# Reordering VectorE work around the SSD state operands in one layer step on eight cores

**Profile.** One profiled execution on the slowest core, in us unless ns is written; L12 is line 12 of the kernel. 1 busy time (PEld: TensorE's weight loads), 2 busy tenths in 40 slices (PEclk: granted clock), 3 DMA queues, 4 the chain that ended last, 5 costly groups with the idle time before them and its releaser, 6 DMA issues.

```text
span 516.4 us, 8640 instructions; the slowest of 8 cores (513.3 to 516.4 us)
## 1 busy us (share of the span) xinstructions
PE 486.4 (94%) x3667; PEld 466.8 (90%) x3667; DVE 227.1 (44%) x512; ACT 151.0 (29%) x301; POOL 54.5 (11%) x41
## 2 busy tenths in 40 slices
PE   3889999999999998969999999998999999999994
PEld 3789999999999998757789999997989999999994
DVE  2797974662841879065853012423242111111003
ACT  1893652340233004105645351213112000101000
POOL 0000000000000000040764560201020000000000
PEclk9999999999999999888999999999999999999998
DMA  8973605700500006003637474399999999992001
GB/s 219 321 234 101 190 4 173 234 1 1 143 1 0 1 2 187 2 2 123 226 123 254 155 198 174 92 304 347 308 335 330 337 324 339 338 331 81 2 1 46
DMA packets 25926, 84.99 MB, mean 165 GB/s; under 512 B 3328, under 2 KB 6432, under 8 KB 25248
## 3 DMA queue, kind: packets, MB, share of 16 engines
q1 hardware_dynamic: 25888, 84.44, 51.0%
HBM read 80.61 MB, written 3.83 MB: 164 GB/s over the span
## 4 chain that ended last, share of the span: by engine, by line
PE 81%; DVE 12%; DMA 2%; ACT 2%; issue 2%; SPq 1%; DVEq 0%; ACTq 0%
PE bank L1084 17%; PE bank L590 11%; PE bank L591 11%; PE bank L592 11%; PE bank L967 9%; PE bank L1100 8%; PE bank L614 3%; DMA X<-in_xT 2%; PE bank L821 2%; PE bank L767 2%; DVE acc L1566 1%; PE bank L842 1%; DVE KTl L1610 1%; DVE wl L290 1%; DVE N L1485 1%
## 5 line engine op out<-in xcount | busy, mean ns | idle before, releaser
L590 PE MATMUL bank<-N,wh 128*128 128x348 f32 (+1 forms) x232 | 76.5, 330 | 1.6 <-DVE N L1485 1.6
L592 PE MATMUL bank<-N,wl 128*128 128x348 f32 (+1 forms) x232 | 74.4, 321 | 0.0
L591 PE MATMUL bank<-N,wh 128*128 128x348 f32 (+1 forms) x232 | 74.4, 320 | 0.0
L1084 PE MATMUL bank<-Y,s 128*128 128x144 f32 x560 | 68.9, 286 | 0.0
L1084 PEld LDWEIGHTS bank<-Y,s 128*128 128x128 f32 x560 | 68.7, 190 | 0.0
L967 PE MATMUL bank<-Y,s 128*128 128x144 f32 x368 | 46.3, 286 | 0.5 <-ACT Y L1436 0.5
L967 PEld LDWEIGHTS bank<-Y,s 128*128 128x128 f32 x368 | 45.7, 190 | 0.8 <-issue 0.7
L590 PEld LDWEIGHTS bank<-N,wh 128*128 128x128 f32 x232 | 43.6, 188 | 2.2 <-DVE N L1485 1.8
L591 PEld LDWEIGHTS bank<-N,wh 128*128 128x128 f32 x232 | 43.6, 188 | 0.2
L592 PEld LDWEIGHTS bank<-N,wl 128*128 128x128 f32 x232 | 43.6, 188 | 0.0
L290 POOL TENSOR_TENSOR wl<-raw,wh 128x1024 fp32r<-128x1024 f32 x16 | 39.4, 2478 | 27.7 <-ACT wh L280 27.5
(11 more groups left out here) (349 smaller groups left out, 819.6 us busy)
## 6 DMA issues: line engine op xcount, KB each, us to landing
s<-in_wall SPq DMA_DIRECT2D x85, 512.0 KB, 17.7
raw<-in_wall SPq DMA_DIRECT2D x45, 512.0 KB, 9.9
X<-in_xT SPq DMA_DIRECT2D x2, 696.0 KB, 11.5
X<-in_xT SPq DMA_DIRECT2D x1, 1392.0 KB, 16.6
mr<-in_memT SPq DMA_DIRECT2D x1, 1024.0 KB, 6.4
mraw<-in_memT SPq DMA_DIRECT2D x2, 512.0 KB, 6.9
out_mk<-mk SPq DMA_DIRECT2D x1, 1024.0 KB, 6.3
ck<-in_cmk SPq DMA_DIRECT2D x1, 1024.0 KB, 11.9
```

What stands on the lines that cost most here:

```text
L590: mm(out, ah, bh, start=(i == 0), stop=False)
L591: mm(out, ah, bl, start=False, stop=False)
L592: m = mm(out, al, bh, start=False, stop=(i == last))
L1084: m = mm(B[2 * (f % 4) + q][:, 0:NO], late(n)[:, ck(k)], Y[:, k, :], start=(k == 0), stop=(k == KT - 1))
```

**Starting point.**

| what | value |
|---|---|
| median of 3 runs | 520.52 us (519.59 to 539.46) |
| the profiled execution, its own time | 518.18 us |
| its span, slowest core (core 2) | 516.4 us |
| spans of the eight cores | 513.3 to 516.4 us |
| mean granted TensorE clock of a core | 0.986 to 0.992 |
| busy: TensorE, weight load, VectorE, ScalarE, GpSimd | 486.4, 466.8, 227.1, 151.0, 54.5 us |
| share of the chain that ended last: TensorE, VectorE | 81%, 12% |

**Task.**

```python
z, xbc, dt_raw, q, k, v = split(rms_norm(x, g_pre_mix) @ w_in)
xs, bm, cm = split(silu(causal_conv(xbc)))
dt = softplus(dt_raw + dt_bias); acum = cumsum(dt * -exp(a_log))
y_diag = (cb * exp(acum_l - acum_s)) @ (xs * dt)
y_off = exp(acum) * (cm @ state_before)
y = (y_diag + y_off + d_skip * xs) * silu(z)
y_ssd = grouped_rms_norm(y) * ssm_norm_w
q, k = rope(q, pos), rope(k, pos)
att = softmax(q1 @ k1) - lam * softmax(q2 @ k2)
y_att = head_rms_norm(att @ v) * subln_w * (1 - lam_init)
h = x + rms_norm(concat(y_ssd, y_att) @ w_out, g_post_mix)
mk, mv = rms_norm(mem) @ wk_x, rms_norm(mem) @ wv_x
```

**Change tried.** VectorE does both halves of the last piece of the key rope after the scaled SSD operands instead of before the SSD columns; the buffers of the rope are swapped so that this piece lies in `rt0`. ScalarE's first `tm_out` of the second nine then waits for seven rope pieces, and the one for token block 0 for all eight. The low parts of the first two memory weights go from GpSimd to VectorE, ahead of raw y. On TensorE the past products come ahead of the waits for the other SSD operands; the products and the product from the state follow the fourth unit of the second nine instead of the fifth and sixth. Raw y is made in two steps, each counted in `s_yd`: the product with the decays, after which the scores may overwrite its banks, and the two sums. The first scores come one unit earlier and wait for the first step alone; the next unit, the turning of y and the memory load wait for both. `y_stat`, a memory high and a memory low move as well.

```diff
--- before.py
+++ after.py
@@ -87,7 +87,7 @@
 
 
 def low_on_dve(n):
-    return n < I_MK
+    return n < I_MK + 2
 
 
 def build(nc, xT, xo, memT, wall, wdt, consts, vecs, rows, kc, vc, h0, sconv, cmk, cmv,
@@ -321,8 +321,8 @@
 
         TM = [(n, jj, t) for jj, n in enumerate((I_VA, I_VB)) for t in (6, 7, 8, 0, 1, 2, 3, 4, 5)]
 
-        TM_S = len(TM) - 2
-        TMB = [6 + i % 2 if i < NT else (5 if i < TM_S else 3, 2)[i % 2] for i in range(len(TM))]
+        TM_S = len(TM) - 3
+        TMB = [6 + i % 2 if i < NT else (2, 5 if i < TM_S else 3)[i % 2] for i in range(len(TM))]
 
         by_head = lambda ap: ap.rearrange("p (h q) -> p h q", h=SH)
         by_att = lambda ap: ap.rearrange("p (h e) -> p h e", h=H)
@@ -454,7 +454,7 @@
             for n in range(I_MK + 1, I_MK + 5):
                 weight(n)
 
-            sp.wait_ge(s_yd, 2)
+            sp.wait_ge(s_yd, 4)
             sp.wait_ge(s_kept, 2)
             for i in range(2):
                 sp.dma_start(g("mraw")[:, 4 * i:4 * i + 4, :], memT[:, 4 * i:4 * i + 4, :]).then_inc(ld[f"mem{i + 1}"], 16)
@@ -528,8 +528,6 @@
             pool.wait_ge(s_off, 1)
             nc.gpsimd.tensor_copy(g("xddk"), g("xdd")[:]).then_inc(s_kept, 1)
             pool.wait_ge(s_kept, 2)
-            for n in range(I_MK, I_MK + 2):
-                low(n)
 
             pool.wait_ge(tm_mm, len(TM))
             nc.gpsimd.tensor_copy(g("Kc")[:, :, PAST:PAST + DS], g("KTl")[:, :, SEQ:W]).then_inc(b_k, 1)
@@ -758,14 +756,14 @@
                 half = lambda gr: slice(256 * gr, 256 * gr + 256)
                 s = slice(0, DS)
                 pe.wait_ge(s_past, 1)
-                pe.wait_ge(s_mt, 2)
-                pe.wait_ge(s_xdt, 2)
-                pe.wait_ge(ld["state"], 32)
 
                 for gr in range(2):
                     for t in range(PT_):
                         m = mm(B[0][:, half(gr)], Btok[:, t, ck(gr)], xtok[:, t, half(gr)], start=(t == 0), stop=(t == PT_ - 1))
                 m.then_inc(s_p2, 1)
+                pe.wait_ge(s_mt, 2)
+                pe.wait_ge(s_xdt, 2)
+                pe.wait_ge(ld["state"], 32)
                 for h in range(SH):
                     mm(B[3][:, SP_ * h:SP_ * h + SP_], g("E")[:, h, :], g("xdt")[:, SP_ * h:SP_ * h + SP_], start=True, stop=True)
 
@@ -793,7 +791,7 @@
                 m.then_inc(s_off, 1)
 
             def y_turn():
-                pe.wait_ge(s_yd, 2)
+                pe.wait_ge(s_yd, 4)
                 pe.wait_ge(m_rs, 1)
                 for t in range(2):
                     m = tr(B[7][:, 480 + 8 * t:488 + 8 * t], g("rsm")[0:8, ck(t)], ident[0:8, 0:8])
@@ -891,13 +889,16 @@
 
             ssd_sums()
             for i in range(NT, len(TM)):
+                if i == TM_S:
+                    pe.wait_ge(s_yd, 4)
                 tm_unit(i)
-                if i == NT + 4:
+                if i == NT + 3:
                     ssd_products()
-                if i == NT + 5:
                     ssd_from_state()
                 if i == TM_S:
                     y_turn()
+                if i == TM_S + 1:
+                    y_stat()
                 if i == TM_S - 1:
 
                     pe.wait_ge(s_yd, 2)
@@ -906,7 +907,6 @@
                     scores(0)
 
             scores(1)
-            y_stat()
             probs_turn(0)
             pe.wait_ge(tm_ev, len(TM))
             mem_k(0)
@@ -1246,6 +1246,8 @@
                     act.wait_ge(t_mm, 12)
                     act.wait_ge(rp_add, 2)
                 if i == NT:
+                    act.wait_ge(rp_add, 7)
+                if i == NT + 3:
 
                     act.wait_ge(rp_add, 8)
                 if not jj:
@@ -1281,13 +1283,12 @@
             act_f(sms[s, 40:48], sms[s, 16:24], ACT.Exp).then_inc(s_exp, 1)
             act.wait_ge(s_E, 2)
             act_f(g("Es_")[s], g("Es_")[s], ACT.Exp).then_inc(s_exp, 1)
-            for i in range(NT + 3, NT + 5):
-                tm_out(i)
+            tm_out(NT + 3)
             high(I_MK)
             high(I_MK + 1)
             act.wait_ge(s_p2, 1)
             act_f(g("ST")[:], B[0][:, :], ACT.Copy).then_inc(s_st, 1)
-            for i in range(NT + 5, TM_S):
+            for i in range(NT + 4, TM_S):
                 tm_out(i)
 
             def memory_high(h):
@@ -1306,15 +1307,16 @@
                     act_f(g(f"E{c}{h % 2}")[:, :], S_BANK[c][:, :], ACT.Exp, bias=am[:, 8 * h + 2 + c:8 * h + 3 + c], scale=0.125,
                           accum_out=am[:, 8 * h + 4 + c:8 * h + 5 + c]).then_inc(a_exp, 1)
 
+            memory_high(0)
             tm_out(TM_S)
             exps(0)
             act.wait_ge(s_yg, 2)
             act_f(g("yq")[:], g("yg")[:], ACT.Square).then_inc(x_sq, 1)
-            memory_high(0)
+            memory_high(1)
             tm_out(TM_S + 1)
-            memory_high(1)
             act.wait_ge(x_stat, 5)
             rstd(g("yr")[:].rearrange("p a n -> p (a n)"), B[6][:, 0:2 * NO], eps5, 1.0 / 256, x_rs)
+            tm_out(TM_S + 2)
             high(I_MK + 2)
             high(I_MK + 3)
 
@@ -1687,6 +1689,9 @@
             rope_first(1, g("rtq"), 1, [(0, NO, 0)], g("Q"))
             rope_second(1, g("rtq"), 1, [(0, NO, 0)], g("Q"))
 
+            def rope_buffer(i):
+                return g(f"rt{(i + (i > 2)) % 2}")
+
             def key_rope(i):
 
                 pair, c = divmod(i, 3)
@@ -1695,20 +1700,21 @@
                 dve.wait_ge(pj_mm, pj_no[ja + 1, c])
                 if i >= 2:
                     dve.wait_ge(rp_add, i + 1)
-                rope_products(g(f"rt{i % 2}"), B[pj_bank(ja, c)][:, 0:w], B[pj_bank(ja + 1, c)][:, 0:w], c0, w).then_inc(pj_ev, 2)
+                rope_products(rope_buffer(i), B[pj_bank(ja, c)][:, 0:w], B[pj_bank(ja + 1, c)][:, 0:w], c0, w).then_inc(pj_ev, 2)
 
             def key_first(i):
-                rope_first(2 + i, g(f"rt{i % 2}"), i // 3, rope_pieces(i % 3), g("KTl"))
+                rope_first(2 + i, rope_buffer(i), i // 3, rope_pieces(i % 3), g("KTl"))
 
             def key_second(i):
-                rope_second(2 + i, g(f"rt{i % 2}"), i // 3, rope_pieces(i % 3), g("KTl"))
+                rope_second(2 + i, rope_buffer(i), i // 3, rope_pieces(i % 3), g("KTl"))
 
             dve.wait_ge(cv_silu, I_K)
             for i in range(6):
                 key_rope(i)
                 if i not in (0, 3):
                     key_second(i - 1)
-                key_first(i)
+                if i < 5:
+                    key_first(i)
                 if i == 2:
                     key_second(2)
                     low(I_KB)
@@ -1717,7 +1723,6 @@
                     dt_chain()
                     low(I_VB)
                     low(I_VB + 1)
-            key_second(5)
 
             sm, sms, E, Es_, s = g("sm"), g("sms"), g("E"), g("Es_"), slice(0, DS)
             dve.wait_ge(s_p1, 1)
@@ -1763,9 +1768,16 @@
             dve.wait_ge(t_ev, 12)
             scaled(T_OWN, P, 0, g("xdt"), g("xdd"), g("sm"))
             scaled(T_S, DS, 1, g("xdts"), g("xdds"), g("sms"))
-            def y_raw(i, r, y, m, off, diag, t):
-
-                lnk(TT(by_head(y[0:r, :]), by_head(off[0:r, :]), bc(m[0:r, 24:32].unsqueeze(2), [r, SH, SP_]), ALU.mult))
+            key_first(5)
+            key_second(5)
+            low(I_MK)
+            low(I_MK + 1)
+            def y_off(i, r, y, m, off):
+                TT(by_head(y[0:r, :]), by_head(off[0:r, :]), bc(m[0:r, 24:32].unsqueeze(2), [r, SH, SP_]), ALU.mult).then_inc(s_yd, 1)
+
+            def y_raw(i, r, y, diag, t):
+
+                dve.wait_ge(s_yd, i + 1)
                 lnk(TT(y[0:r, :], y[0:r, :], g("xtok")[0:r, t, :], ALU.add))
                 TT(y[0:r, :], y[0:r, :], diag[0:r, :], ALU.add).then_inc(s_yd, 1)
 
@@ -1775,8 +1787,10 @@
             dve.wait_ge(s_xdt, 2)
             dve.wait_ge(s_p2, 2)
             dve.wait_ge(s_off, 1)
-            y_raw(0, P, g("yo"), sm, B[0], B[3], T_OWN)
-            y_raw(1, DS, g("ys"), sms, B[1], B[7], T_S)
+            y_off(0, P, g("yo"), sm, B[0])
+            y_off(1, DS, g("ys"), sms, B[1])
+            y_raw(0, P, g("yo"), B[3], T_OWN)
+            y_raw(1, DS, g("ys"), B[7], T_S)
             decayed(g("ST"), sm)
             lnk(decayed(g("h0t"), sms))
 
@@ -1811,6 +1825,7 @@
                 m.then_inc(m_lo, 1)
 
             maxes(0)
+            memory_low(0)
             dve.wait_ge(s_kept, 2)
             dve.wait_ge(t_mm, 13)
             dve.wait_ge(dp_silu, 2)
@@ -1820,14 +1835,13 @@
             dve.wait_ge(m_st, 2)
             CP(g("rtm")[:], B[7][:, 480:496].rearrange("p (t h) -> p t h", h=8)[:, :, 0]).then_inc(m_tk, 1)
             probs(0)
-            memory_low(0)
             memory_low(1)
-            maxes(1)
             dve.wait_ge(x_rs, 5)
             for j in range(4):
                 m = STT(out=Y[:, j, :], in0=yg[:, j, :], scalar=vec[:, V_SSM + j:V_SSM + j + 1], in1=g("yr")[:, j // 2, :],
                         op0=ALU.mult, op1=ALU.mult)
             m.then_inc(s_yo, 1)
```

(1 more changed line is left out.)

**Effect.** The edit saved 0.69% of the run time.

The changed kernel took 516.5 us (median) against 520.52 us; the ratio is 0.9931 with a 95% interval of 0.9906 to 0.9956. Measured once more on another chip it took 516.83 against 519.69 us, 0.995 (0.9935 to 0.9966). So the change makes the kernel faster by 0.3 to 0.9%. In some executions the cores of one die show a granted clock of 0.94 or less and take some per cent longer (on the chip of the first four experiments cores 4 to 7 in every one), and the ratios leave such executions or cores out.

A forecast was written before the change was run, and what follows sets the result against it. TensorE was taken to bound the kernel: 13 us lost before in the stretch from 190.6 to 247.1 us, 8 to 9 after, so some 5 us faster. Forecast 515.5 us, range 511.0 to 520.0.

The forecast's parts named there:

- Two gaps close: TensorE's waits of 2.4 us ahead of the past products and 4.4 us ahead of the first scores both go.
- the new gap: Ahead of the product from the state TensorE waits 6 us, with 2 to 3 us more at half clock.
- the first gap: Ahead of the past products: 2.4 us go, as operands are ready near 199.6 us and four units end near 202.
- the second gap: Ahead of the first scores: 4.4 us go, as two-step y takes some 4 us, hidden behind two units.
- Kept to the end: First turning of probabilities comes some 5 us earlier, near 242 instead of 247.1 us; the rest follows TensorE and keeps that.
- better case: If the second memory weight lands early enough, nearly all of the lost time is won: 510 us.
- counter-case: Late weights and the later memory load delay the memory products too: another wait of some 7 us, for 523 us.

The follow-up runs named there:

- the first four experiments: Changed kernel, one edit each, against the kernel before: state copy ahead of highs 0.989; weight issued early 0.980; rope halves back 0.977; lows back on GpSimd 0.996.

**Why the prediction was right on the time and wrong on a cause.**

The prediction was 515.5 us, some 5 us faster, with a range of 511.0 to 520.0 us; measured were 516.5 us and, on another chip, 516.83 us.

**The cause of the outcome.** The change closes two gaps of TensorE and opens one, and ends 3 to 4 us ahead. Before, TensorE waited 2.4 us ahead of the past products and 4.4 us ahead of the first scores of the attention, plus 1.2 us later; after, it waits 4.0 to 7.7 us, by core, ahead of the product from the state, and runs at a granted clock of 0.50 (1.2 GHz) for a time behind that wait. The new wait is for the second memory weight, which is loaded late. Its issue stands behind the last rope half in the SyncE queue, the change ends that half at 211.0 us on the slowest core instead of 194.3 on its slowest core before, and ScalarE's copy of the state stands behind the weight's high part. That is shown: with the issue of this one transfer moved ahead of the queue's wait for the rope and all else as changed, the wait shrank to 0.3 us, and the stretch of TensorE from its last SSD turning to the first turning of the probabilities from 50.2 to 54.3 us down to 44.2 to 44.6. Before the change it was 54.0 to 56.6 us. So of the 10 to 12 us that were to be had, the new wait and the low clock behind it keep 6 to 10, core for core 1.0 to 2.5 us more than the wait alone.

**Two gaps close: right.** That the new gap would open, at which instruction and for which transfer, was right too: rope half, queue, weight, high, copy. The last step is one of order alone. On the slowest core the products that the copy reads were out of TensorE near 210 us, and the copy ran at 220.8, directly behind the high. The Trainium skill (TensorE: Matmul & The Clock Gate, "Architectural detail: the array is 16× 32×32, not 1× 128×128") calls the queue of ScalarE a strict FIFO, first in, first out; the trace agrees, with these 11 us beside it. With the copy put ahead of the high parts, the wait for it was gone.

**The size of the new gap: a spread where one number was put.** The prediction reckoned with one landing of 5.5 us and came to a gap of 6 us. That 5.5 was the median of ten unlike loads, which landed in 3.4 to 9.8 us, and it is partly luck that it came near: the weight in question landed in 4.3 to 7.4 us on the eight cores of one execution of the changed kernel, and the gap was 4.5 to 7.7 us. The time is that of the slowest core, so the late end of the spread counts: in that execution the three cores with gaps of 4.5 to 4.8 us ended after 509.6 to 510.9 us, the five with 6.6 to 7.7 us after 513.3 to 515.7. On the slowest core 10.4 us of the stretch were still lost (54.3 us against the 43.9 without gaps), where the prediction put 8 to 9. That goes with a gain of 3 to 4 us in place of 5; of so small a difference a part can be noise.

**What closes the first gap: wrong.** The prediction closed this gap, the 2.4 us ahead of the past products, by taking the two halves of the last rope piece out from ahead of the SSD columns in VectorE's order, so that the past products' operands come earlier, together with putting the products behind four units. The step that fails is the first: the rope halves need not move. This is the line of VectorE, in the kernel before on its slowest core, that makes the past products' operand, the scaled past tokens:

```profile
198.09 3.89 DVE L1747 TENSOR_TENSOR xtok<-xtok,wdec 128x3584 f32<-128x3584 f32 x1
```

These were ready at 202.0 us and the units ended at 205.0; TensorE waited on to 207.4 for operands that only the later products read. Three wait lines moved behind the past products, nothing else changed, closed that gap and gave 0.994 (0.9916 to 0.9963). And with the rope halves back in their old place and the rest of the change kept, TensorE waited for nothing between 180 and 300 us; the slowest of cores 0 to 3 took 516.8 us against 528.8 before on that chip, a ratio of 0.977. There the scaled past tokens came only 0.05 us ahead of the product that reads them. The moved halves make this 2.3 us on the slowest core, which TensorE had no use for, and they are what opens the new gap: without them the change would have been worth over 2%.

**What closes the second gap: right, with one part more than needed.** The prediction said that raw y, made in two steps and free of GpSimd's low parts, takes some 4 us behind two units of TensorE. It took 3.9 us, against 7.1 us before, and was complete 2.4 to 3.4 us ahead of the first scores in the changed kernel and 1.6 us ahead with the rope halves back. So the first scores, which wait for the first step alone, would have found the whole of y ready: the split was not used. With the low parts back on GpSimd raw y took 7.1 us again; then the split was used, the first scores still waited for nothing, and the product from the state still waited 4.1 to 6.9 us. By these times either part was enough beside the earlier products; what those do alone, no run separates.

**Kept to the end: right.** With the rope halves back the stretch is 10 to 12 us shorter than before and the slowest of cores 0 to 3 ends 12.0 us earlier. The prediction's better case, 510 us if the weight lands early enough, fits the run with the weight issued early: its ratio of 0.980 would make 510 us of the 520.52 (an estimate, as that run was on another chip). The counter-case of the prediction, in which the later memory load delays the next stage, did not come up in the changed kernel, where the product from the state was TensorE's one wait; it showed when the copy of the state alone was moved ahead of the highs: there up to 4.2 us came back as a wait for y's squares, behind the memory load.

**What to carry to other kernels.**

An instruction that is moved takes along all that waits for its semaphore (the counter by which one engine tells another that it is done): before moving it, list the waits on its count in every queue, the one that issues transfers above all, and follow each to the next instruction of the bounding engine. When a wait list stands ahead of a group of products, give each product only the waits for what it reads; here that cost nothing and gave as much as the whole reordering. Size a transfer's landing by loads that are issued in the same way, and by its late cores, as the slowest core sets the time.

**What the runs showed of the hardware that was not expected.**

The same transfer, issued behind the same instruction on eight cores, held ScalarE for 4.2 to 7.3 us in one execution of the changed kernel: cores 0, 4 and 6 waited 4.2 to 4.4 us, the other five 6.2 to 7.3 us. In the kernel before it landed in 3.8 to 8.0 us.

A short idle time of TensorE doesn't cost the same on every core. Before the change all cores waited 2.4 us ahead of the past products; on cores 0 and 2 these then took 7.97 us, on the other six 6.28 us, and 6.21 to 6.31 us in the kernels where no wait stood ahead of them. On cores 0 and 2 the mean granted clock from 205 to 215 us was 0.83, on the other six 1.00. Cores 0 and 2 were also the two slowest, with spans of 515.5 and 516.4 us against 513.3 to 514.6.

Beside GpSimd's subtractions, of the operations of raw y only those that read both inputs from SBUF, the on-chip memory of the tiles, slow down: the sums of `yo` and `xtok` and of `ys` and `xtok` took 2.42 and 2.17 us instead of 0.67, while those with an input in a PSUM bank, where TensorE's products land, stayed at 0.67 to 0.69 us. The Trainium skill (SBUF — State Buffer, "Who interferes with whom") states this rule: an instruction of VectorE with two SBUF inputs contends with GpSimd instructions that read SBUF, and one with at most one such input, outside the 2-port performance modes, doesn't. The trace agrees, with the numbers just given.
